# Mixer B's scan, the output projection and the MLP in one block, with a new order of the first projection jobs

## Chip, cores and metric

The kernel runs on one core of one Trainium2 chip. The metric is the device time of one execution in microseconds; lower is better. Engines are named as the profile does: PE (TensorE), PEld (its weight loads), DVE (VectorE), ACT (ScalarE), POOL (GpSimd), SP (SyncE, which issues nearly all DMAs).

## What is computed

A diffusion backbone with two layers serves 128 context tokens and 1024 latent tokens, d_model 1024, all in fp32. For each layer, cut to what matters here:

```python
sh1, sc1, gt1, sh2, sc2, gt2 = split(silu(cond) @ w_ada + b_ada, 6)     # cond: c or c_ctx
h = rms_norm(x, g_pre_mix) * (1 + sc1) + sh1
z = h @ w_in                       # columns for mixers A, B and C
out_a = attention(qa, ka, va)      # 6 heads, all latents and context
hn  = rms_norm(mlstm_forward + mlstm_backward, out_norm)      # mixer B, 4 heads, 64x64 state
out_b = sigmoid(o) * hn
out_c = neighbourhood_attention(qc, kc, vc)
x = x + gt1 * rms_norm(concat(out_a, out_b, out_c) @ w_out, g_post_mix)
h = rms_norm(x, g_pre_ffn) * (1 + sc2) + sh2
x = x + gt2 * rms_norm(square(relu(h @ w_up)) @ w_down, g_post_ffn)
```

The output tuple holds the new x of both groups, the context keys and values, and mixer B's final states.

## The kernel before, in words

Tokens lie in nine tiles of 128 (eight latent tiles, then the prompt), or three column groups `n` of 384 (`CW`). Products keep fp32 accuracy by splitting both factors into a rounded high part and a low part: ACT casts (`piece_high`, L2462 in the tail, L1483 in the projection), POOL subtracts for weights (`piece_low`, L2547, L1621), DVE subtracts for activations (`split_low`, L2571; `h_lo`, L1176), and PE makes three matmuls of each product (high x high, high x low, low x high). A weight piece is 128 x 1024; raw pieces come by DMA into a ring of three slots, `w_raw`. Each engine runs a program of its own, in the order written, and waits on semaphores; `act_step`, `dve_step` and `pool_step` wait for the engine's own last instruction.

**Sections.** A layer is four sections with a barrier of all engines and a clearing of semaphores between them: `project_and_attend` (input projection, mixer A), `mixer_c`, `mixer_b`, `tail` (output projection, residual, MLP). A section reuses memory: B's queries and keys lie where the high parts of columns 0 to 5 of the mixed output go, B's ring of modulation weights where their low parts go, and B's K, V, gates and work rows lie at the start of the free stack.

**The start (layer 0 only).** `first_scalar` squares each tile of x, POOL makes the roots, DVE scales, and PE transposes tile after tile (`first_tensor`, L1103), ACT and DVE copying back half a tile each. Behind the ninth tile PE multiplies the sixteen pieces of two modulation vectors (`mods.multiply_piece`, L444), each a 512 KB load into a ring of eight; SP may issue load `c` when piece `c - 8` has been used (L436). After the loads of w_ada come those of the first three pieces of w_in (L316), the constants, and the gate weights. Then ACT modulates and rounds the transposed x (`first_high(act, n)`, L1135 and L1140, eight blocks k for each group n), DVE makes the low parts and modulates every second block (L1174, L1176), and a job of piece 0 waits for every block's low part (`in_low`). ACT's order is: cast piece 0, group 0, cast piece 1, groups 1 and 2, cast the gate weights (L1568, 2176 columns; POOL makes their low part at L1635), and then the jobs.

**Jobs.** The input projection is a list of jobs `("piece", p, n)`, 24 matmuls each, p outer and n inner, then nine gate jobs behind piece 4, and so on. PE computes job q into bank q % 4. ACT evicts it (`evict`, L1495), and at job q + 1 PE transposes job q's columns (L1354) and ACT copies them back (L1545). PE waits for the eviction of job q before it turns it. After the third group of piece p, ACT casts piece p + 2.

**Mixer B.** 18 items (direction, tile), both directions in turn. For item i PE computes scores and a masked exponent, ACT takes the exponential (L2049) and scales the inter-chunk part (L2056), DVE weighs (L2116), PE applies to V (L1996), DVE finishes (L2123 to L2141); POOL gates and normalises a completed tile (L2076 to L2089) after ACT's square sums (L2041). The last two tiles are gated and normalised by DVE (L2152, L2156) after all items. In between PE multiplies the pieces of six (layer 0) or four (layer 1) modulation vectors, which SP streams (L436); ACT turns them into columns (L482, L485). SP then loads the first three pieces of w_out as six half loads (L333, L334), stores the final prompt states, waits for all of it and the block ends.

**Tail.** PE turns tiles 0 to 2 of B's output (`turn_b`, L2339, two transposes), ACT and DVE split all eight column blocks of a tile (`split_high`, `split_low`: columns 6 and 7 are B's, 0 to 5 those of A and C), and PE runs output steps `out(n, k)` for n of 3 and k of 8, 18 matmuls each (L2376 to L2378); after each of the first six it turns one more tile of B. SP loads three tiles of x (L2285) at step 2, then piece 3 and on, each as soon as its slot's low part has been made. Then come 48 groups of `up` and `down`, the MLP.

The functions that the diff touches:

## Time and profile before

| | us |
|---|---|
| median of 3 runs | 3305.88 (3305.64 to 3308.94) |
| the profiled execution, its own time | 3308.1 |
| its span, first to last instruction | 3306.2 |
| mean granted TensorE clock | 0.981 of full |

The page gives each engine's busy time over the span. A timeline row gives the start, the duration, the engine, the line of the kernel and the instruction with output and inputs; rows of the same kind that follow each other are merged, with their count. In brackets is how long the engine had stood idle and what released it. PE rows are modelled as pipelined, so neighbours overlap.

### The profile page before, as it was taken

The page shows a single profiled execution, that of the slowest core. Times are in us where ns is not written, and L with a number is a line of the kernel's source. Part 1 is how long each engine was busy: PE and PEld are TensorE (multiplying, and loading weights), DVE is VectorE, ACT ScalarE, POOL GpSimd, SP SyncE. Part 2 cuts the span into 40 slices and gives each one's busy share as a digit, 9 for nine tenths or more (in the row PEclk, how much of TensorE's full clock was granted, in tenths as well). Part 3 has the DMA queues.
Part 4 walks back from the last instruction along what each step waited for, and adds up shares of the span by engine and source line. Part 5 has one row for each costly group of instructions (what it writes and reads, how often), then busy time and mean ns, then how long its engine had stood idle before and what let it go on. Part 6 is the DMA issues. An engine that isn't in the chain of part 4 may idle for free. (4 is left out here: it accounts for less than half of the span.)

```text
span 3306.2 us, 50013 instructions
## 1 busy us (share of the span) xinstructions
PE 3142.2 (95%) x19554; PEld 2828.1 (86%) x19554; DVE 1340.9 (41%) x2213; ACT 1532.2 (46%) x3036; POOL 1494.5 (45%) x850
## 2 busy tenths in 40 slices
PE   5999999979999999999979999999799999999998
PEld 4999888757799989989979998987678999999997
DVE  4254477656611231141124435776665113113112
ACT  6223465555544554464442234655556444444443
POOL 2342001236755665565534320021576556556554
PEclk8999999989999999999989999999899999999999
DMA  6134402774534443444431253056554444344443
GB/s 231 40 90 118 119 17 92 234 253 153 164 123 128 145 139 125 147 140 127 141 99 46 83 137 95 17 160 205 156 181 132 128 147 144 125 128 160 129 126 121
DMA packets 359688, 433.33 MB, mean 131 GB/s; under 512 B 35512, under 2 KB 291272, under 8 KB 358944
## 3 DMA queue, kind: packets, MB, share of 16 engines
q1 hardware_dynamic: 359312, 430.01, 41.5%
q8 instruction: 157, 2.57, 0.3%
q14 instruction: 75, 0.61, 0.1%
q10 hardware_dynamic: 144, 0.13, 0.0%
HBM read 375.50 MB, written 54.58 MB: 130 GB/s over the span
## 5 line engine op out<-in xcount | busy, mean ns | idle before, releaser
L2547 POOL TENSOR_TENSOR w_lo<-w_raw,w_hi 128x1024 fp32r<-128x1024 f32 x432 | 1054.0, 2441 | 708.0 <-ACT w_hi L2462 708.0
L2462 ACT CAST w_hi<-w_raw 128x1024 fp32r<-128x1024 f32 x432 | 453.2, 1049 | 910.4 <-PE ps L2394 539.8
L2577 DVE TENSOR_TENSOR u_lo<-mix,u_hi 128x384 fp32r<-128x384 f32 x192 | 270.8, 1411 | 1187.2 <-ACT u_hi L2473 1187.2
L2392 PE MATMUL ps<-h_hi,w_hi 128*128 128x384 f32 x1536 | 518.2, 337 | 5.3 <-ACT mix L2469 5.3
L2394 PE MATMUL ps<-h_hi,w_lo 128*128 128x384 f32 x1536 | 517.5, 337 | 0.0
L2393 PE MATMUL ps<-h_lo,w_hi 128*128 128x384 f32 x1536 | 516.7, 336 | 0.0
L2409 PE MATMUL ps<-w_hi,u_hi 128*128 128x512 f32 x1128 | 445.7, 395 | 0.0
L2411 PE MATMUL ps<-w_hi,u_lo 128*128 128x512 f32 x1128 | 445.3, 395 | 0.0
L2410 PE MATMUL ps<-w_lo,u_hi 128*128 128x512 f32 x1128 | 444.5, 394 | 0.0
L1323 PE MATMUL ps<-h_hi,p_w_hi 128*128 128x384 f32 x960 | 332.9, 347 | 15.7 <-POOL p_w_lo L1621 9.2
L1325 PE MATMUL ps<-h_hi,p_w_lo 128*128 128x384 f32 x960 | 325.2, 339 | 0.0
L1324 PE MATMUL ps<-h_lo,p_w_hi 128*128 128x384 f32 x960 | 325.1, 339 | 0.0
L2392 PEld LDWEIGHTS ps<-h_hi,w_hi 128*128 128x128 f32 x1536 | 288.6, 188 | 14.3 <-issue 6.1
L2393 PEld LDWEIGHTS ps<-h_lo,w_hi 128*128 128x128 f32 x1536 | 288.8, 188 | 8.3
L2394 PEld LDWEIGHTS ps<-h_hi,w_lo 128*128 128x128 f32 x1536 | 288.7, 188 | 0.0
L2411 PEld LDWEIGHTS ps<-w_hi,u_lo 128*128 128x128 f32 x1128 | 211.4, 187 | 50.8
L1621 POOL TENSOR_TENSOR p_w_lo<-w_raw,p_w_hi 128x1024 fp32r<-128x1024 f32 x40 | 95.8, 2395 | 351.4 <-ACT p_w_hi L1483 351.4
L2410 PEld LDWEIGHTS ps<-w_lo,u_hi 128*128 128x128 f32 x1128 | 211.6, 188 | 42.3
L2409 PEld LDWEIGHTS ps<-w_hi,u_hi 128*128 128x128 f32 x1128 | 211.6, 188 | 42.2
L1323 PEld LDWEIGHTS ps<-h_hi,p_w_hi 128*128 128x128 f32 x960 | 182.7, 190 | 18.4 <-POOL p_w_lo L1621 13.5
L1324 PEld LDWEIGHTS ps<-h_lo,p_w_hi 128*128 128x128 f32 x960 | 182.8, 190 | 0.0
L1325 PEld LDWEIGHTS ps<-h_hi,p_w_lo 128*128 128x128 f32 x960 | 182.3, 190 | 0.0
(313 smaller groups left out, 5155.7 us busy)
## 6 DMA issues: line engine op xcount, KB each, us to landing
w_raw<-in_w_ffn_up SPq DMA_DIRECT2D x192, 512.0 KB, 4.1
w_raw<-in_w_ffn_down SPq DMA_DIRECT2D x192, 512.0 KB, 3.2
ring<-in_w_ada SPq DMA_DIRECT2D x80, 512.0 KB, 5.6
w_raw<-in_w_in SPq DMA_DIRECT2D x34, 512.0 KB, 3.8
out_y_sample<-x SPq DMA_DIRECT2D x32, 512.0 KB, 2.9
w_raw<-in_w_out SPq DMA_DIRECT2D x30, 512.0 KB, 3.3
x<-out_y_sample SPq DMA_DIRECT2D x24, 512.0 KB, 4.2
w_raw<-in_w_out SPq DMA_DIRECT2D x36, 256.0 KB, 5.1
```

Source lines behind the costliest of these rows:

```text
L1323: pe.matmul(bank(q, CW), wh[:, k, :], hi[:, k, cc], start=(k == 0), stop=False)
L1324: pe.matmul(bank(q, CW), wh[:, k, :], lo(n)[:, k, :], start=False, stop=False)
L1325: mm = pe.matmul(bank(q, CW), wl[:, k, :], hi[:, k, cc], start=False, stop=(k == KD - 1))
L2392: pe.matmul(ps[:, 6, 0:CW], wh[:, k, :], hi[:, k, cc], start=(k == 0), stop=False)
L2393: pe.matmul(ps[:, 6, 0:CW], wh[:, k, :], lo(n)[:, k, :], start=False, stop=False)
L2394: mm = pe.matmul(ps[:, 6, 0:CW], wl[:, k, :], hi[:, k, cc], start=False, stop=(k == KD - 1))
L2409: pe.matmul(ps[:, b, :], a, w_hi[:, s % 3, cc], start=first, stop=False)
L2410: pe.matmul(ps[:, b, :], a, w_lo[:, s % 3, cc], start=False, stop=False)
L2411: mm = pe.matmul(ps[:, b, :], a_lo, w_hi[:, s % 3, cc], start=False, stop=end)
L2462: act.copy(w_hi[:, i % 3, :], raw[:, i % 3, :]).then_inc(sem("piece_hi"), 1)
L2547: pool.tensor_tensor(w_lo[:, i % 3, :], raw[:, i % 3, :], w_hi[:, i % 3, :].bitcast(F32), ALU.subtract).then_inc(sem("piece_lo"), 1)
L2577: dve.tensor_tensor(u_lo[:, j % 2, m, :], square[:, i % 2, :], u_hi[:, j % 2, m, :].bitcast(F32), ALU.subtract).then_inc(sem("m_u_lo"), 1)
```

## The change

**The start, layer 0.** The wait for the conditioning moves ahead of the transposes, and the first three modulation pieces are multiplied after tiles 6, 7 and 8. Jobs 0 to 5 become pieces 0 and 1 in turn over the groups. `first_high` works on half a group (four blocks) and is called between the jobs; piece 1 is cast between the halves of group 0. POOL makes the low parts of four pieces ahead of that of the gate weights, which ACT casts at job 6. DVE rounds its constants after group 1.

**The seam, both layers.** `mixer_b` no longer opens a block and a section; it hands its engine programs to `mix_and_tail`, which runs them ahead of the tail's own in one block. Its work rows are placed by hand behind B's loaded data. Pieces 0 to 2 of w_out are cast and lowered, and columns 0 to 5 of tiles 0 to 2 split, between B's last items; B's own columns are split in separate steps, and its tiles are turned after output steps 2 to 6. The low parts' slots are used in the order 0, 2, 1.

```diff
@@ project_and_attend
+                if l == 0:
+                    jobs[0:6] = [("piece", p, n) for n in range(3) for p in range(2)]
@@ first_tensor
+                        pe.wait_ge(sem("cond_ready"), 1)
                         for t in range(NT):
...
                             mm.then_inc(sem("in_turned"), 1)
-                        pe.wait_ge(sem("cond_ready"), 1)
+                            if t >= 6:
+                                mods.multiply_piece(pe, t - 6)
                         for v in range(2):
                             for k in range(KD):
-                                mods.multiply_piece(pe, v * KD + k)
+                                if v * KD + k >= 3:
+                                    mods.multiply_piece(pe, v * KD + k)
@@ first_high
-                    def first_high(act, n):
-                        for k in range(KD):
+                    def first_high(act, n, part):
+                        for k in range(4 * part, 4 * part + 4):
@@ ScalarE, start
                             piece_high(0)
                             if l == 0:
                                 act.wait_ge(mods.sem("turned_taken"), 2)
-                                first_high(act, 0)
+                                first_high(act, 0, 0)
                             piece_high(1)
                             if l == 0:
-                                first_high(act, 1)
-                                first_high(act, 2)
-                            act.wait_ge(sem("og_loaded"), 16)
-                            act.copy(og_hi[:, :, :], og_raw).then_inc(sem("og_hi"), 1)
+                                first_high(act, 0, 1)
+                            else:
+                                gates_high()
                             for q, (kind, p, n) in enumerate(jobs):
+                                if l == 0 and q < 4:
+                                    first_high(act, 1 + q // 2, q % 2)
+                                elif l == 0 and q == 6:
+                                    gates_high()
                                 evict(q, kind, p, n)
@@ GpSimd, start
-                            piece_low(0)
-                            piece_low(1)
+                            before_gates = 4 if l == 0 else 2
+                            for p in range(before_gates):
+                                piece_low(p)
                             pool.wait_ge(sem("og_hi"), 1)
@@ mixer_b, ScalarE
+                                if i == nw - 2:
+                                    act.wait_ge(sem("b_keys_scaled"), nw - 2)
+                                    act.wait_ge(sem("first_out_loaded"), 6 * 16)
+                                    piece_high(0)
+                            split_high(0)
+                            split_high(1)
+                            split_high(2)
+                            if nw % per == 0 and nw // per - 1 in mods.columns:
+                                mods.take_turned(act, nw // per - 1)
+                            piece_high(1)
                             square_sums(nw - 2)
                             square_sums(nw - 1)
-                            if nw % per == 0 and nw // per - 1 in mods.columns:
-                                mods.take_turned(act, nw // per - 1)
@@ mixer_b, GpSimd
+                            pool.wait_ge(sem("b_applied"), nw - 2)
+                            piece_low(0)
+                            piece_low(1)
                             norm_output(nw - 3)
+                            pool.sem_inc(sem("b_inner_normed"), 1)
                             for i in (nw - 2, nw - 1):
                                 inverse_root(i)
@@ mixer_b, VectorE
+                            dve.wait_ge(mods.sem("piece_used"), mods.n * KD)
+                            for t in range(3):
+                                split_low(t)
                             finish(nw - 1)
...
+                            dve.sem_inc(sem("b_gated"), 1)
...
+                            dve.sem_inc(sem("b_outer_normed"), 1)
@@ mixer_b, SyncE
                             sp.wait_ge(sem("b_state_stored"), 8 * 16)
                             sp.wait_ge(mods.sem("gate_loaded"), 64)
-                            sp.wait_ge(sem("next_w_loaded"), 6 * 16)
+                            sp.wait_ge(mods.sem("turned_taken"), len(mods.columns))
+                            sp.wait_ge(sem("b_outer_normed"), 1)
@@ mix_and_tail
+                B_TURNS = {2: (0, 1), 3: (2, 3), 4: (4, 5), 5: (6, 7), 6: (8,)}
+                def low_slot(i):
+                    return (0, 2, 1)[i % 3]
...
+                            b_sync(sp)
                             for i in range(N_PIECES):
                                 load_piece(i)
@@ mix_and_tail, TensorE
                                     if k == 0:
                                         if h == 0:
                                             pe.wait_ge(sem("mix_lo"), t + 1)
+                                        if n == 0 and b == 4:
+                                            pe.wait_ge(mods.sem("turned_taken"), len(mods.columns))
...
+                                    elif k == 6 and h == 0:
+                                        pe.wait_ge(sem("mix_b_lo"), t + 1)
...
-                            for t in range(3):
-                                turn_b(t)
+                            b_tensor(pe)
+                            pe.wait_ge(sem("b_exp"), items)
+                            pe.wait_ge(sem("b_inter_scaled"), items)
+                            pe.wait_ge(sem("b_combined"), items - 1)
                             for n in range(3):
                                 for k in range(KD):
                                     out(n, k)
-                                    if n == 0 and k < 6:
-                                        turn_b(3 + k)
+                                    for t in B_TURNS.get(out_piece(n, k), ()):
+                                        turn_b(t)
@@ mix_and_tail, piece_high
+                                elif i == 2:
+                                    act.wait_ge(sem("b_applied"), items)
@@ mix_and_tail, piece_low
+                                elif i == 2:
+                                    pool.wait_ge(sem("b_gated"), 1)
@@ sections
-            mixer_b()
-            close_section()
-            open_section()
-            tail()
+            mix_and_tail()
             close_section()
```

## Rows read from the trace of the kernel before

**Rows 1.** Page, part 1: busy us (share of the span) and instructions.
```profile
PE 3142.2 (95%) x19554; PEld 2828.1 (86%) x19554; DVE 1340.9 (41%) x2213; ACT 1532.2 (46%) x3036; POOL 1494.5 (45%) x850
```

**Rows 2.** Timeline of the start: start us, us, engine, line, instruction, [idle before <-releaser].
```profile
25.67 5.08 SPq L436 DMA_DIRECT2D w_ada_first<-in_w_ada  x8
...
40.12 1.08 PE L444 MATMUL ps<-w_ada_first,condT 128*32 128x256 f32 x8 [0.24 <-DMA w_ada_first<-in_w_ada]
...
43.56 1.30 ACT L1135 ACTIVATE h_hi<-ring,modT 128x384 fp32r<-128x384 f32 x2
...
51.32 1.03 ACT L1483 CAST p_w_hi<-w_raw 128x1024 fp32r<-128x1024 f32 x1
...
60.03 1.85 ACT L1135 ACTIVATE h_hi<-rows_at_lo,modT 128x256 fp32r<-128x256 f32 x4
...
71.12 1.99 ACT L1568 CAST p_og_hi<-gate 128x2176 fp32r<-128x2176 f32 x1
...
94.05 0.49 ACT L1495 ACTIVATE p_work<-ps 128x384 f32<-128x384 f32 x1 [3.63 <-PE ps L1325]
```

**Rows 3.** Windows: engines' busy us, then granted clock, DMA share, GB/s.
```profile
26.00:27.00 1.00, 1.00 (x28) 0.58 (x20) 0.00 (x0) 0.00 (x0) 0.00 (x0) 1.00 0.46 64
...
64.00:66.00 2.00, 0.00 (x0) 0.00 (x0) 1.33 (x4) 1.97 (x5) 0.00 (x0) 0.64 0.74 169
```

**Rows 4.** Waits of TensorE, 46 to 100 us: total, times, longest.
```profile
PE ps L1354 <- ACT p_work L1495: 12.0, 1, 12.0
```

**Rows 5.** Timeline of the seam in layer 0.
```profile
722.10 0.60 SPq L334 DMA_DIRECT2D w_raw<-in_w_out  x1
...
731.92 0.43 DVE L2156 TENSOR_TENSOR mix<-hT,small 128x256 f32<-128x256 f32 x1 [0.97 <-POOL small L2083]
...
736.26 1.29 SPq L2285 DMA_DIRECT2D x<-in_x_sample  x3
...
741.29 0.78 PE L2376 MATMUL ps<-w_hi,h_hi 128*128 128x512 f32 x1
...
757.99 1.05 ACT L2462 CAST w_hi<-w_raw 128x1024 fp32r<-128x1024 f32 x1 [2.36 <-PE ps L2378]
...
779.81 1.56 ACT L2485 COPY y<-ps 128x512 f32<-128x512 f32 x3 [3.09 <-PE ps L2378]
```

**Rows 6.** Timeline of the seam in layer 1.
```profile
2349.27 1.20 ACT L2049 ACTIVATE b_exponents<-ps,b_columns 128x128 f32<-128x128 f32 x4
...
2364.70 0.77 PE L2376 MATMUL ps<-w_hi,h_hi 128*128 128x512 f32 x1
...
2403.21 1.56 ACT L2485 COPY y<-ps 128x512 f32<-128x512 f32 x3 [3.10 <-PE ps L2378]
```

**Rows 7.** DMA issues, 718 to 740 us: count, KB each, median us to landing.
```profile
w_raw<-in_w_out SPq DMA_DIRECT2D x6, 256.0 KB, 6.2
...
w_raw<-in_w_out SPq DMA_DIRECT2D x1, 512.0 KB, 4.3
```

**Rows 8.** Timeline rows for the prices of single instructions.
```profile
47.58 1.03 DVE L1176 TENSOR_TENSOR h_lo<-ring,h_hi 128x384 fp32r<-128x384 f32 x2
...
729.10 0.24 ACT L2041 ACTIVATE b_squares<-mix 128x64 f32<-128x64 f32 x1
...
729.21 1.19 POOL L2083 TENSOR_TENSOR small<-small,minus_half 128x4 f32<-128x4 f32 x1
...
729.33 2.03 ACT L485 ACTIVATE modT<-ps,mlp_mods_g_preT 128x2 f32<-128x2 f32 x8
...
754.70 2.39 POOL L2547 TENSOR_TENSOR w_lo<-w_raw,w_hi 128x1024 fp32r<-128x1024 f32 x1 [2.03 <-ACT w_hi L2462]
...
754.79 0.84 ACT L2456 CAST h_hi<-mix 128x768 fp32r<-128x768 f32 x1
...
755.66 2.25 DVE L2571 TENSOR_TENSOR h_lo<-mix,h_hi 128x768 fp32r<-128x768 f32 x1 [1.83 <-ACT h_hi L2456]
...
2350.26 1.02 ACT L2056 ACTIVATE b_inter<-ps,b_columns 128x65 f32<-128x65 f32 x4
```

More of the change, by code:

```diff
@@ L401, in __init__ @@
                         self.gpre = place[:, end:end + self.n * KD].rearrange("p (n k) -> p n k", n=self.n)
+                        self.gpost_at = end + self.n * KD
                     self.gates = [v for v in range(self.n) if vectors[v][1] in (2, 5)]
@@ L405, in __init__ @@
                     if self.gates:
-                        self.gpost = sb(f"{tag}_g_post_rows", [P, 2, self.QUARTER], own)
+                        self.gpost = place[:, self.gpost_at:self.gpost_at + 2 * self.QUARTER].rearrange("p (n q) -> p n q", n=2)
                 def sem(self, name):
@@ L1555, in queries_high, with gates_high @@
                                 high_parts(act, ps[:, 6 + i % 2, 0:384].rearrange("p (m n) -> p m n", m=3), q=queries(i)).then_inc(sem("a_q_high"), 1)
+                            def gates_high():
+                                act.wait_ge(sem("og_loaded"), 16)
+                                act.copy(og_hi[:, :, :], og_raw).then_inc(sem("og_hi"), 1)
                             if l == 0:
@@ L1640, in _ @@
                             pool.sem_inc(sem("b_gates_cleared"), 1)
-                            for p in range(2, NA + 2):
+                            for p in range(before_gates, NA + 2):
                                 piece_low(p)
@@ L1963, in mod_pieces, with tensor @@
                         return range(v * KD + cuts_[q], v * KD + cuts_[q + 1]) if v < mods.n else ()
-                    with nc.Block() as block:
-                        @block.tensor
-                        def _(pe):
+                    if True:
+                        def tensor(pe):
                             def scores(i):
@@ L2029, in _, with scalar @@
                             modulation(nw)
-                        @block.scalar
-                        def _(act):
+                        def scalar(act, piece_high, split_high):
                             def square_sums(i):
@@ L2409, in down @@
                                     pe.matmul(ps[:, b, :], a, w_hi[:, s % 3, cc], start=first, stop=False)
-                                    pe.matmul(ps[:, b, :], a, w_lo[:, s % 3, cc], start=False, stop=False)
+                                    pe.matmul(ps[:, b, :], a, w_lo[:, low_slot(s), cc], start=False, stop=False)
                                     mm = pe.matmul(ps[:, b, :], a_lo, w_hi[:, s % 3, cc], start=False, stop=end)
@@ L2426, in last_down @@
                                         pe.matmul(ps[:, 2 * i + h, :], a, w_hi[:, s % 3, cc], start=False, stop=False)
-                                        pe.matmul(ps[:, 2 * i + h, :], a, w_lo[:, s % 3, cc], start=False, stop=False)
+                                        pe.matmul(ps[:, 2 * i + h, :], a, w_lo[:, low_slot(s), cc], start=False, stop=False)
                                         mm = pe.matmul(ps[:, 2 * i + h, :], a_lo, w_hi[:, s % 3, cc], start=False, stop=(k == 1))
@@ L2530, in _ @@
                                     split_high(2 + s)
+                                for t in B_TURNS.get(s - 1, ()):
+                                    split_b_high(t)
                                 for u in range(18):
@@ L2614, in h_low @@
                                 dve.tensor_tensor(lo_tile(t), full[:, u % 2, :, :], hi[:, :, t * P:(t + 1) * P].bitcast(F32), ALU.subtract).then_inc(sem("h_lo"), 1)
-                            for t in range(3):
-                                split_low(t)
+                            b_vector(dve, split_low)
+                            dve.wait_ge(mods.sem("gate_loaded"), 64)
                             for s in range(STEPS):
@@ L2631, in _ @@
                                     split_low(2 + s)
+                                for t in B_TURNS.get(s - 1, ()):
+                                    split_b_low(t)
                                 for u in range(18):
```

85 lines of the change are left out of this document (46 added, 39 removed).

## The prediction

> **What bounds the kernel now.** I read the page first, then the core's waits, then the order of time around the places that the diff touches. TensorE is busy for 95% of the span [rows 1], so time can only come out of the few stretches in which it stands still, and the change aims at three: the start of the kernel, and in each of the two layers the seam between mixer B's scan and the output projection. At the start the last modulation weights reach TensorE at 40.12, though the eight loads of that vector were only issued from 25.67 on [rows 2]; DMA had just run dry, 64 GB/s in the microsecond from 26 [rows 3]. ScalarE then modulates the columns from 43.56: eight blocks of column group 0, the cast of weight piece 1 at 51.32, group 1, group 2 from 60.03, and at 71.12 the cast of the gate weights; only behind that come its evictions [rows 2]. TensorE finishes two jobs and waits 12.0 us for the first eviction [rows 4]; meanwhile its granted clock falls to half (0.64 in 64 to 66) [rows 3]. The sixth job's eviction starts at 94.05 [rows 2].
>
> At the seam of layer 0, B's last norm starts at 731.92; the block ends, and the first output matmul starts at 741.29. The wait of ScalarE that ends at 757.99 marks the end of output step 2 (pieces count from 0), and the one that ends at 779.81 the end of step 7 [rows 5]. In layer 1 the first output matmul is at 2364.70 and step 7 ends at 2403.21 [rows 6]. A step is 18 matmuls; five of them with three turns of B's tiles take 779.81 - 757.99 = 21.8 us, 4.3 each.
>
> **Part 1, modulation weights.** Three of the first vector's eight pieces are now multiplied between the last transposes of x, in gaps where TensorE waits for the next normed tile. The same matmuls run, none is added. What moves is the release of the ring: loads 8, 9 and 10 can be issued from about 22 instead of 25.67, so DMA does not run dry. The lower bound of the gain is what the dry stretch lost: 0.8 us in the one shown microsecond and somewhat less on either side, 2.4 in all as I estimate; the upper is the 3.6 us by which the first issue moves, and a little more from a full queue. I take 3.3. The first projection piece stands behind these weights in the same SP queue and comes earlier with them. Modulation then starts at 43.56 - 3.3 = 40.3, called S.
>
> **Part 2, order of the first jobs (layer 0 alone).** Pieces 0 and 1 now alternate over the column groups, and ScalarE evicts between half groups. Its path to the end of modulation: the two groups of latent columns 51.32 - 43.56 = 7.8 each, the mixed group 71.12 - 60.03 = 11.1 [rows 2], one weight cast 1.0, three evictions at 0.49 and two copies back of the same size: 7.8 + 7.8 + 11.1 + 1.0 + 2.5 = 30.2. VectorE's last low part and TensorE's last three matmuls add about 1.0, so job 4 (piece 0, group 2) ends at S + 31.2; a turn and job 5 take 4.5 more (evictions are 4.5 apart when TensorE is full: the 0.49 row waits 3.63 and has 0.4 of other work behind it). Job 5 ends at S + 35.7. Before it was 94.05 - 43.56 = 50.5. Gain 14.8. TensorE executes the alternate piece's jobs while ScalarE modulates, so the 12.0 us hole disappears and the half clock behind it too. What waits next is TensorE on ScalarE's modulation in group 2, for some 3 us.
>
> Nothing behind this may be late: the cast of gate weights, 1.99 [rows 2], moves to job 6 and has eight jobs of cover; GpSimd now lowers pieces 2 and 3 first, and its gate part is needed at job 15. SP issues the same loads; slot 0 of the raw ring is freed by the low part of piece 0 as before. VectorE rounds its constants after group 1, before the copy back of job 1 needs them. All of it costs nothing, with at least 15 us of jobs as cover. After job 5 TensorE is the bound, so I carry both gains through: 18.1.
>
> **Part 3, the seam.** It removes a block end per layer and splits columns of A and C before B's last norms. But it adds waits, and I follow each queue.
>
> ScalarE, layer 0: ahead of the last item's exponential it now waits for the six half loads of w_out. The last is issued at 722.10 + 0.60 [rows 5], and lands 6.2 later, 728.9 [rows 7]. Queued behind: cast 1.05 [rows 5], exponential 1.2 [rows 6], scaling 1.0, a row copy, four square sums at 0.24, three splits at 0.84, the turned scale row 2.03 [rows 8], and the cast of piece 1, which ends near 738.7. VectorE needs the exponential (731.0), weighs, finishes item 16 and splits low. A split beside GpSimd takes 2.25, and GpSimd's 2.39 lies over most of it; 384 columns alone take 0.52 (1.03 for two), so 768 should be 1.0 [rows 8]. GpSimd has nothing then, so I take 1.0: first output matmul at 735.1 instead of 741.29, 6 us earlier. The Trainium skill, GPSIMD Engine Reference, Specifications, has VectorE and GpSimd share SBUF interfaces and contend where a VectorE instruction has two SBUF inputs. By that rule, the trace agrees; with 2.25 for each split output would start 1.3 later, and the sum would not move, since what follows sets the time.
>
> What follows is GpSimd: low part of piece 1 from 738.7 to 741.1, norm of tile 15 (a root and a multiply, 2.1 as I estimate), two roots (1.5 each: the first's power runs from 729.21, and the multiply behind the second starts at 731.92), and only then the low part of piece 2, 746.2 to 748.6 [rows 5, 8]. Step 0 takes some 5.4, its first part at half clock, and step 1 waits for piece 1 until 741.1 and is done at 745.4, so TensorE stands 3 us. SP stands behind B's last norm, 746.6: three loads of x in 1.29 [rows 5], then piece 3, landing 4.3 after its issue [rows 7], so 752.8; cast and low part bring 756.4. That is the start of step 3; before it started just after 757.99. Gain 1.6 here. From there the tiles of B are turned in steps 2 to 6: seven turns are left instead of three, at 0.25 (half a matmul for each of two transposes) 1.0. In step 3 a turn waits for low parts behind 1.05 + 0.84 of ScalarE, two casts of a third of that width and three late VectorE splits of 2.25: about 2 us once, 0.3 later. Layer 0: 1.6 - 1.0 - 2.3 = -1.7, a loss.
>
> Layer 1: w_out landed long before, so nothing waits. The cast delays the exponential of 2349.27 [rows 6] by 1.05; the same chain gives a first output matmul at 2356 instead of 2364.70, piece 2 lowered at 2367.1, B normed at 2365.2, x loads and piece 3 landed at 2372.3, step 3 from 2376.0 against 2381.4 (2403.21 - 21.8). Gain 5.4 - 1.0 - 2.3 = 2.1.
>
> The seams' sum is +0.4. Their unknown is the overlap on GpSimd and SP: if no low part were late the full early starts would stay, 6.2 + 8.7 less 2.0 = +13; if each hole is 4 us deeper, -8.
>
> **Sum.** 14.8 + 3.3 + 0.4 = 18.5, against the profiled execution (3308.1 us, span 3306.2). That lies 2.2 over the median of 3305.88; the same stretch is saved from either: 3287.4.
>
> **Rivals.**
> 1. *The seams pay in full.* For it: the first output matmul really comes 6 to 9 earlier. Against it: GpSimd's queue and SP's wait on B's last norm. Time 3305.9 - 18.1 - 13 = 3275. Chance 0.12.
> 2. *Late weights and a fallen clock at the seams.* TensorE falls to half clock in the new holes: it did while idle from 62 to 66 [rows 3], and the hole ahead of step 3 is as long in layer 1. At four holes with some 1.5 each and the -8 bound half reached: 3287.4 + 6 + 4 = 3297. The Trainium skill, TensorE: Matmul & The Clock Gate, What's actually happening, says that the throttled state is the default and activity releases it. By that rule the early start at half clock buys less than its length; the trace agrees in that the clock was still half when the blocks changed. Chance 0.14.
> 3. *The start keeps its hole.* If job 4 is held by something else (piece 1 arriving late, since its landing follows piece 0's in the queue), the gain of part 2 halves: 3287.4 + 7.5 = 3295. A piece 1 landing later than S + 4 would have to show; the old cast of it at 51.32 waited for nothing. Chance 0.06.
> 4. *Slower.* One place: SP's wait for B's last norm ahead of x and all later w_out pieces. Each later piece passes ScalarE and GpSimd in order; if piece 3 landed over 9 us later than I have it in both layers (after 762 in layer 0), all of 18 would be gone; 13 later, as slow landings would make it if x and three pieces share the queue, gives 3306 + 8 = 3314. Landings of 4.3 speak against it. Chance 0.04.
> 5. *It does not do what it says* at the start (the waits make the alternating jobs run in the old time), with only the seams' 0.4: 3305. Chance 0.04.
>
> **How the numbers follow.** My forecast has 0.60. The range takes rival 1's edge and rivals 2 and 3: 3276 to 3299. 0.2% is 6.6 us, about what a measurement here can tell from no change; faster by more than that means under 3299.3: 0.60 + 0.12 + 0.12 + 0.05 = 0.89. Within: 0.07. Slower: 0.04.
>
> **What would show it.** The wait of 12.0 us gone; six jobs evicted by about 76 instead of 94; last modulation piece by 37; granted clock not at half any more from 64 on. At the seams: the first output matmul 6 to 9 us earlier after B's scan, then holes of about 3 us ahead of steps 2 and 3, ScalarE idle ahead of the last exponential in layer 0 for about 10 us, none in layer 1. The prediction is wrong if job 5 ends later than 80, or if steps 2 and 3 follow without a hole, or if the seams take more than 5 us away.

## The result, and the profile after

The changed kernel takes 3300.64 us (median of 12 runs, 3296.22 to 3305.5) beside 3306.1 for the kernel before (12 runs): ratio 0.998, 95% interval 0.9971 to 0.9989. It is 0.2% faster; I had forecast 3287.4 with a range up to 3299, so the time lies above the range. The profiled execution took 3299.1, its span is 3297.3 against 3306.2: 8.9 saved. Medians and ratios are over fast runs: one run of the kernel before, beside the last experiment below, took 5368.65 at a granted clock of 0.637 and is left out.

The timeline of the start in the changed kernel, to be read against [rows 2]:

```profile
22.05 7.00 SPq L437 DMA_DIRECT2D w_ada_first<-in_w_ada  x8
...
37.54 0.87 PE L445 MATMUL ps<-w_ada_first,condT 128*32 128x256 f32 x8 [0.73 <-DMA w_ada_first<-in_w_ada]
...
40.74 1.30 ACT L1141 ACTIVATE h_hi<-ring,modT 128x384 fp32r<-128x384 f32 x2
...
76.29 0.49 ACT L1502 ACTIVATE p_work<-ps 128x384 f32<-128x384 f32 x1 [2.71 <-PE ps L1332]
```

The windows of the two stretches of [rows 3] (engines' busy us, then granted clock, DMA share, GB/s):

```profile
26.00:27.00 1.00, 1.00 (x24) 0.63 (x20) 0.00 (x0) 0.00 (x0) 0.00 (x0) 1.00 1.02 402
...
64.00:66.00 2.00, 2.00 (x15) 1.96 (x14) 0.91 (x3) 2.00 (x5) 0.00 (x0) 1.00 0.99 214
```

And all waits of TensorE from 46 to 100 us, where 12.0 stood in one piece [rows 4]:

```profile
PE ps L1330 <- DVE h_lo L1182: 2.2, 4, 0.8
```

DMA no longer runs dry in the first window, the last modulation piece comes 2.6 earlier (37.54 for 40.12), modulation starts 2.8 earlier, the sixth job is evicted at 76.29 instead of 94.05, the hole of 12.0 is gone and the clock is whole in the second window. The start gives 17.8; forecast 18.1.

Then the seam of layer 0, which was [rows 5]. SP's queue and the engines in order of time:

```profile
697.54 1.91 SPq L437 DMA_DIRECT2D ring<-in_w_ada  x2
...
702.75 0.68 SPq L334 DMA_DIRECT2D w_raw<-in_w_out  x1
...
712.16 1.04 ACT L2519 CAST w_hi<-w_raw 128x1024 fp32r<-128x1024 f32 x1 [13.34 <-DMA w_raw<-in_w_out]
713.12 1.14 ACT L2068 ACTIVATE b_exponents<-ps,b_columns 128x128 f32<-128x128 f32 x4
...
718.22 0.77 PE L2427 MATMUL ps<-w_hi,h_hi 128*128 128x512 f32 x1 [0.80 <-DVE h_lo L2627]
...
729.27 2.34 POOL L2604 TENSOR_TENSOR w_lo<-w_raw,w_hi 128x1024 fp32r<-128x1024 f32 x1
729.41 2.48 DVE L2189 TENSOR_TENSOR mix<-hT,small 128x256 f32<-128x256 f32 x1 [1.25 <-POOL small L2109]
731.67 0.50 PE L2427 MATMUL ps<-w_hi,h_hi 128*128 128x512 f32 x1 [2.23 <-POOL w_lo L2604]
732.04 0.33 SPq L2328 DMA_DIRECT2D x<-in_x_sample  x1
...
741.01 1.04 ACT L2519 CAST w_hi<-w_raw 128x1024 fp32r<-128x1024 f32 x1 [16.80 <-DMA w_raw<-in_w_out]
...
744.54 0.79 PE L2427 MATMUL ps<-w_hi,h_hi 128*128 128x512 f32 x1 [7.97 <-POOL w_lo L2604]
...
751.82 0.77 PE L2386 MATMUL ps<-ident_sb,mix 128*128 128x128 f32 x4 [1.36 <-DVE h_lo L2632]
...
771.04 1.07 ACT L2542 COPY y<-ps 128x512 f32<-128x512 f32 x2 [2.77 <-PE ps L2429]
```

Read it from below. Step 7 ends at 771.04, only 8.8 ahead of 779.81 [rows 5], where 19.8 had been in hand at the start of B's scan (17.8 from the start of the kernel and 2.0 picked up on the way, which the kernel with the new start alone does not have). TensorE stands 7.97 ahead of step 3; the chain behind it is a low part, a cast, and a load: ScalarE waited 16.80 for piece 3. SP could issue that load only after three loads of x, and those only after B's last norm, which itself took 2.48 beside GpSimd's low part. ScalarE's other long wait, 13.34, is the one ahead of the last exponential.

To compare seams of different executions I count from each layer's first score matmul of B's scan (630.61 and 2268.17 before, 610.81 and 2256.24 after). The columns are the first output matmul, the first of step 3, and ScalarE's first copy of the finished sums. This is my own count over the traces, not a view of the profile:

```
                               layer 0                      layer 1
                     first out  step 3  step 7 ends   first out  step 3  step 7 ends
before                 110.7    127.3     149.2         96.5     113.1     135.0
after                  107.4    133.7     160.2         89.4     112.3     138.8
new start only         108.8    125.4     147.3         97.6     114.2     136.1
part 1 only            112.7    129.3     151.2         97.6     114.2     136.0
seams only             107.4    133.7     160.2         88.2     111.1     137.6
x behind               107.3    125.4     149.8         88.2     104.5     128.9
wait kept, x behind    104.8    126.5     154.5         88.2     107.0     133.4
w_out early             99.9    126.1     152.6         90.4     113.4     139.8
turns first            106.9    132.9     157.5         90.8     113.7     137.9
exponential first      104.0    128.7     155.2         88.5     111.3     137.8
low part 2 later       106.6    130.8     158.8         88.3     109.1     135.6
x behind, w_out early  101.2    120.9     144.7         90.6     106.8     131.2
all repairs            105.7    122.0     144.8         89.9     105.9     128.7
same, w_out in layer 0 102.3    118.7     141.5         89.5     105.5     128.3
```

Each row is one execution, and executions of one code differ. "before", "new start only" and "part 1 only" run the same instructions in these stretches: 147.3 to 151.2 in layer 0, 135.0 to 136.1 in layer 1. "after" and "seams only" share theirs, and "all repairs" and "same, w_out in layer 0" share those of layer 0, where they are 3.3 apart. All of this lies ahead of the first output matmul. From there to the end of step 7 the three old seams take 38.5 each, in both layers and within 0.1. The two new ones take 52.8 and 52.7 in layer 0, and 49.4 each in layer 1. So a difference behind the first output matmul can be read to some tenths, one ahead of it in layer 0 only where it exceeds some 4. Against "before" the change costs 11.0 in layer 0 and 3.8 in layer 1.

### The profile page after: what moved, and what is told of

The parts are those of the page before. It is cut to its first block and busy times, and to the rows that moved or that the text cites. A ratio compares the mean times of both kernels' runs of the same rounds, so it can differ in the third digit from the quotient of the medians.

```text
span 3297.3 us, 49987 instructions
## 1 busy us (share of the span) xinstructions
PE 3136.8 (95%) x19554; PEld 2822.5 (86%) x19554; DVE 1344.9 (41%) x2213; ACT 1531.7 (46%) x3036; POOL 1497.0 (45%) x850
```

## The experiments

Each was timed beside the kernel before on the same chip, in four runs or more.

**Start alone and seams alone.** The kernel before with parts 1 and 2 of the diff, and with all the rest of it.

> The kernel before with parts 1 and 2 of the change alone (modulation weights between the transposes, new order of the first jobs in layer 0); the seams are the old ones. Theory: the start gained what was forecast (17.7 in the trace of the changed kernel at 89 us against 18.1), some 2 more come by drift up to the seam of layer 0, and the new seams gave 11 back there and 2 in layer 1. Then this kernel takes about 3306 - 18 = 3288, and the first output matmul of layer 0 comes about 18 to 20 earlier than 741.29, with the distance from there to the end of step 7 (38.5) as before. Rival: the gain of the start is lost at that seam in any form, since the loads ahead of it queue up in the DMA when everything comes 18 earlier; then 3296 to 3301, and the seam of layer 0 is longer than before here too.

> The kernel before with part 3 alone (scan, output projection and MLP in one block, columns of A and C split ahead); the start is the old one. Theory: the seams cost 9 to 13 by themselves: 3315 to 3319, with TensorE idle about 8 us ahead of output step 3 in layer 0 and 6.5 in layer 1. Rival, my forecast's own sum for the seams: they gain 0.4, so 3306. Rival by the early arrival (the seam only loses because the start came 18 earlier): 3306 or less as well.

Measured 3288.88 (before 3304.7; ratio 0.995, 0.9938 to 0.9963) and 3317.93 (ratio 1.0034, 1.0022 to 1.0047). The traces put TensorE 17.1 earlier behind the start in the one, and in the other 10.9 later behind the seam of layer 0 and 10.2 behind both. The two parts hardly touch each other: -17.1 and +10.2 give -6.9, and the whole change has -8.9 in its trace; in medians -15.8 and +13.2 give -2.6, and the whole has -5.5. In the seams-only kernel TensorE waits 7.9 ahead of step 3 although its start is the old one:

```profile
PE ps L2413 <- POOL w_lo L2590: 7.9, 1, 7.9
PE ps L2372 <- DVE h_lo L2618: 1.5, 2, 1.3
```

Both rivals fall: the gain of the start isn't lost at the old seam, and the seam loses without an early start.

**The wait and the loads of x.**

```
-    sp.wait_ge(mods.sem("turned_taken"), len(mods.columns))
-    sp.wait_ge(sem("b_outer_normed"), 1)
...
     for i in range(N_PIECES):
         load_piece(i)
-        if i == 2:
+        if i == 5:
+            sp.wait_ge(mods.sem("turned_taken"), len(mods.columns))
+            sp.wait_ge(sem("b_outer_normed"), 1)
             for u in range(3):
                 load_x(u)
```

> The changed kernel, but SP's wait for B's last norm and the three loads of x stand behind output piece 5 instead of ahead of piece 3. Theory: piece 3 was late for two reasons, SP stood at that wait until B was normed and three loads of 512 KB went ahead of it (1.27 each at some 400 GB/s). With both gone, piece 3 lands before step 2 ends; the holes ahead of step 3 (7.97 in layer 0, 6.5 in layer 1) and the half clock behind them (some 2 each) vanish, less 1 to 3 for turns that now wait: 3300.6 - 16 = 3285, within 3 of it. Rival: the loads land late whatever their order, because slots, casts and low parts are handed on one after the other; then piece 3 would still arrive within 3 us of where it did and the time falls by 4 at most, to 3297.

Measured 3280.5 (before 3304.7; ratio 0.9925, 0.9912 to 0.9937), a larger gain than the 3285 expected, whose margin was 3. SP issues piece 3 right behind piece 0's low part, x 16 us later:

```profile
718.41 15.63 SPq L337 DMA_DIRECT2D w_raw<-in_w_out  x3
734.14 1.37 SPq L2326 DMA_DIRECT2D x<-in_x_sample  x3
```

and all that TensorE still waits for from 735 to 780, where the changed kernel has 8.0, 1.5 and 0.8, is

```profile
PE ps L2386 <- DVE h_lo L2632: 0.9, 2, 0.7
PE ps L2427 <- ACT y L2542: 0.8, 1, 0.8
```

Step 7 ends 10.4 earlier in layer 0 and 9.9 in layer 1. No wait for x shows up there: it is first added at 770.0, 36 us after SP issued it. With no load ahead of them, the three pieces take 3.3 from issue to landing (median), where they took 7.6 behind x in the changed kernel.

To split the two reasons, only the loads of x moved (`if i == 2` becomes `if i == 5`, the waits stay ahead of piece 3):

> The changed kernel with only the three loads of x moved behind output piece 5; SP's wait for B's last norm stays ahead of piece 3. It splits what the run with both moved gained (8.2 to 10.3 at each seam in its trace). Theory: both reasons count. The loads of x ahead of piece 3 are three times 0.43 of SP's time and three times 1.27 of transfer, so without them piece 3 lands 5 earlier, step 3 starts about 5 earlier in each layer, and half of its half clock remains: 3300 - 10 = 3290, within 2. Rival 1: the wait is all of it, since the queue serves the small remainder anyway: 3298 to 3300. Rival 2: the three loads of x are all of it: 3281.

Measured 3293.69 (before 3305.76; ratio 0.9961, 0.9948 to 0.9975): between the rivals, but above the 3290 expected, within 2: the loads of x are worth less than I thought. In layer 1 three executions start their output at the same 88.2: step 7 ends at 137.6 with the seams as changed, at 133.4 with x moved, at 128.9 with the wait moved as well. So there the three loads are 4.2 and the wait 4.5. In layer 0 the first output matmul came 2.6 earlier in this execution, so I count from that matmul: 52.8 with the seams as changed, 49.7 with x moved, 42.5 with both, which makes 3.1 for the loads and 7.2 for the wait. Over both layers that is about 7.4 and 11.7, and the ratios say the same, 6.3 and 11.9. Both reasons count, and the wait is the larger one.

**What GpSimd and VectorE do to each other.** `pool.wait_ge(sem("b_gated"), 1)` ahead of the low part of piece 2 becomes `pool.wait_ge(sem("b_outer_normed"), 1)`.

> The changed kernel, but GpSimd takes the low part of output piece 2 only when VectorE has finished B's last norm (a wait on another count, nothing else). It measures what the two engines do to each other: VectorE's last 256-column norm took 2.5 beside GpSimd's low part and 0.43 alone. Theory: alone it takes 0.43 again, SP is released 2 earlier, and so are x and piece 3, while the low part of piece 2 starts 0.7 to 1 later, in front of a step that waits for it; the hole ahead of step 3 shrinks by 2 in each layer: 3300.6 - 3 = 3297.5. Rival: the norm is long for another reason (its operands, or the wait inside it) and stays at 2.5; then the time rises by 1 to 5 with the later low part: 3304.

```profile
726.11 0.43 DVE L2189 TENSOR_TENSOR mix<-hT,small 128x256 f32<-128x256 f32 x1 [3.08 <-POOL small L2109]
727.78 0.42 DVE L2189 TENSOR_TENSOR mix<-hT,small 128x256 f32<-128x256 f32 x1 [1.25 <-POOL small L2109]
```

The second norm takes 0.42 instead of 2.48 once GpSimd stands still; the median is 3296.56 (before 3305.86; ratio 0.9971, 0.996 to 0.9982), and in layer 1 step 3 starts 2.0 earlier than in the seams-only kernel, whose output starts at the same 88.2, though piece 2 is lowered later. In layer 0, counted from the first output matmul, step 3 starts 2.1 earlier too (24.2 for 26.3), but 1.5 of it is lost again by the end of step 7. The contention is shown by this pair of rows: same instruction, same operands, only the neighbour changed. That the kernel is faster for it is shown by the traces and not by time, since the interval overlaps with the changed kernel's (0.9971 to 0.9989).

**Late output weights in layer 0.**

```
     for c in range(3, mods.n * KD):
+        if c == mods.n * KD - 2:
+            for k in range(3):
+                load_output_weights(sp, k, sem("first_out_loaded"))
         mods.load(sp, c)
...
-    for k in range(3):
-        load_output_weights(sp, k, sem("first_out_loaded"))
```

> The changed kernel, but the six half loads of output pieces 0 to 2 are issued ahead of the last two modulation pieces instead of behind them; the state stores stay where they are. The DMA engines stand nearly idle from 695 to 700 (share 0.29) because the last two loads wait for ring slots. Theory: the output weights use that gap; the last modulation piece reaches TensorE at about 702 instead of 706.6, ScalarE no longer stands 13 us ahead of the last exponential, and the first output matmul of layer 0 comes about 7 earlier than 718.2; the rest follows: 3300.6 - 7 = 3294. In layer 1 nothing changes. Rival: the DMA queue carries the same bytes in the same time, so that what the output weights win the modulation pieces lose: 3299 to 3301. Rival on the far side: the last modulation pieces come later by the 6 us of the half loads and hold up the scan: 3304.

Measured 3296.47 (before 3304.7; ratio 0.9979, 0.9968 to 0.999): by time alone not told apart from the changed kernel. The trace says why: layer 0 wins what was expected (first output matmul 7.5 earlier, end of step 7 too, 7.7), but a part is lost in layer 1 (139.8 against 138.8), where I had expected nothing. The last modulation pieces now come behind the output weights, and TensorE waits for them in layer 1 (from 2315 to 2330, where the changed kernel has no such row):

```profile
PE ps L445 <- DMA ring<-in_w_ada: 1.8, 2, 1.1
```

The same wait stands in layer 1 of the two other kernels that have the edit there (1.9 and 1.0) and in none without it, so the wait comes of the edit. What it costs at the end isn't shown: the first output matmul, 90.4, lies among those of kernels without the edit (88.2 to 90.8).

**The exponential ahead of the cast** (`if i == nw - 2` becomes `if i == nw - 1` in front of ScalarE's wait for the first output weights):

> The changed kernel, but ScalarE casts output piece 0 behind the last item's exponential and scaling instead of ahead of them. Theory: in layer 0 ScalarE stood 13.3 us for piece 0's load with the last exponential queued behind it, so that the last item, the first output matmul and B's last norm were all tied to that load; now B's last item runs during the wait, and the first output matmul comes 2 to 3 earlier than 718.2, B's norm some 2 as well: 3300.6 - 3 = 3298. In layer 1, where the load waits for nothing, the exponential comes 1.1 earlier and piece 0's low part up to 2 later: 0. Rival: the cast's place costs nothing in layer 0, because piece 0's load is what everything needs anyway, and in layer 1 the later low part of piece 0 costs 2: 3302.

Measured 3296.08 (before 3305.86; ratio 0.9977, 0.9967 to 0.9988). ScalarE now runs the last item during the wait:

```profile
696.94 1.15 ACT L2068 ACTIVATE b_exponents<-ps,b_columns 128x128 f32<-128x128 f32 x4
698.58 0.93 ACT L2075 ACTIVATE b_inter<-ps,b_columns 128x65 f32<-128x65 f32 x4 [0.49 <-PE ps L2011]
...
709.56 1.04 ACT L2519 CAST w_hi<-w_raw 128x1024 fp32r<-128x1024 f32 x1 [4.91 <-DMA w_raw<-in_w_out]
```

First output 3.4 earlier and step 7 ends 5.0 earlier in layer 0. Not all of that is the edit: the output weights landed 1.9 earlier after the scan's start in this execution (99.5 for 101.4). Counted from the cast of piece 0 to the end of step 7, the stretch is 55.7 instead of 58.9, so 3.1 is the edit's, as expected. In layer 1 step 7 ends 1.0 earlier, which is inside the spread. By time this kernel isn't told apart from the changed one either. The rival's 2 of loss did not come.

**B's turned tiles first** (in each step the two lines that split B's tiles change places with the two that split the next tile of A and C, on ScalarE and VectorE).

> The changed kernel, but in each output step ScalarE and VectorE split B's turned tiles ahead of the next tile of A and C, not behind it. Theory: after step 3 a turn waits for the low part of the pair before it, which stands behind a split of 768 columns and its 2.5 us; steps 3 to 7 take 26.5 in both layers against 21.8 before. With the order changed the turns' waits (1.5 in layer 0, 1.2 in layer 1) go: 3300.6 - 2.5 = 3298. Rival: the longer stretch is not the turns' order but half clock in step 3 and the late slots behind it; then the stretch stays at 25.5 or more and the time at 3300.

Measured 3298.34 (before 3305.86; ratio 0.9982, 0.9973 to 0.9991), which the changed kernel's own interval takes in: no verdict by time. In the trace the turns' waits are gone from both layers, and step 3 to the end of step 7 takes 24.6 and 24.2 instead of 26.5, a little more than expected; what else is in the stretch (below) stays.

**Part 1 of the start alone.**

> The kernel before with part 1 alone: three modulation pieces multiplied between the last transposes of x, everything else as before. Theory: the forecast's 3.3 for it (the trace of the changed kernel has modulation start 2.8 earlier, 40.74 against 43.56), and TensorE's hole of 12.0 ahead of the first eviction is as long as before: 3306 - 3 = 3303, the sixth job evicted at 91. Rival: the old order of the first jobs hides or eats it, since ScalarE's path is bound there by the arrival of weight piece 1 and not by its own start; then 3305 to 3306.

Measured 3304.03 (before 3305.76; ratio 0.9995, 0.9986 to 1.0004): inconclusive by time. In its trace modulation starts at 40.38, the sixth job is evicted at 90.06 (4.0 earlier) and the hole is as it was:

```profile
PE ps L1357 <- ACT p_work L1498: 12.0, 1, 12.0
```

So of the 17.1 to 17.8 of the start, 4.0 is part 1 (forecast 3.3) and 13 to 14 part 2 (forecast 14.8); with the 2.8 that modulation came earlier in the changed kernel's own trace, part 2 is 15.0.

**Repairs together.** First x behind and the output weights early, then all four (with the exponential and the turns), then the same with the output weights early in layer 0 alone (`if l == 0 and c == mods.n * KD - 2`).

> The changed kernel with both repairs: x and SP's wait for B's last norm behind piece 5, and the six half loads of output pieces 0 to 2 ahead of the last two modulation pieces. Alone they took some 18.7 and 2.7 to 5 off the time. Theory: they act on different waits (piece 3's landing; the landing of the last modulation piece and of piece 0), so the sum holds: 3280.5 - 5 = 3275.5, and both the old kernel and the changed one are beaten by 25 to 30. Rival: with the output started earlier, low parts on GpSimd become the bound of steps 2 to 7, and half of the second gain is given back: 3278.

> The changed kernel with four repairs: x and SP's wait behind piece 5, the first output weights ahead of the last two modulation pieces, ScalarE's cast of piece 0 behind the last exponential, and B's turned tiles split first. Theory: the first two gave 20.7 in their joint trace (first output matmul of layer 0 at 712.3). The cast behind the exponential gave 5 in layer 0 where piece 0 landed at 712; with that load at 704.7 the last item still waits about 5 for it, so 2 to 4 are left to gain in layer 0 and 0 to -1 in layer 1; the turns' order has 0.4 and 0.9 of waits left to take. Sum 3279 - 3 = 3276. Rival: GpSimd's low part of piece 0 and VectorE's splits, which share time, bound the first output matmul whatever comes ahead: 3279 or more.

> The version with all four repairs, but the first output weights go ahead of the last two modulation pieces in layer 0 alone; in layer 1 they stay behind them. There the earlier loads did harm: nothing waits for the output weights in layer 1, while the last modulation piece came later and the last items of B's scan started at 77.4 after the scan's start instead of 75.2, in both kernels that had the edit (76.5 with all four repairs). Theory: layer 1 gets these 1.4 to 2.2 back and layer 0 stays as it is: 3277.9 - 2 = 3276, and in the trace the first output matmul of layer 1 is 88.5 after the scan's start instead of 89.9. Rival: the 2 are spread of the transfers and not the edit; then 89.9 again and 3278.

Measured 3279.92 (before 3305.86; ratio 0.9928, 0.9915 to 0.994), 3277.88 (before 3305.76; ratio 0.9912, 0.9898 to 0.9925) and 3276.14 (before 3307.6; ratio 0.9908, 0.9891 to 0.9925). The first pair doesn't add up in time: x alone had 3280.5. In the trace layer 0 is 5.1 better than with x alone and layer 1 2.4 worse, with the wait for modulation pieces just found; 3279.92 is above both the 3275.5 that I expected and the rival's 3278.

With all four the end of step 7 in layer 0 did not come the 2 to 4 earlier that I expected (144.8 against 144.7). Two things took the gain. TensorE waited 6.0 for a modulation piece against 3.8 in the first pair. And two of the repairs get in each other's way. With the exponential first, ScalarE's copy of the last modulation row stands ahead of the cast of output piece 0, and with the output weights early it is this copy that ScalarE waits for, not the weights. So the cast starts at 713.83, where it started at 704.73 in the first pair:

```profile
712.59 0.37 ACT L472 COPY mlp_mods_rows<-ps 128x256 f32<-128x256 f32 x1 [9.37 <-PE ps L453]
...
713.83 1.03 ACT L2520 CAST w_hi<-w_raw 128x1024 fp32r<-128x1024 f32 x1
```

VectorE then splits beside GpSimd's low part of piece 0 (4.23 for the three splits, where they took 2.70), as the rival had it, and the first output matmul comes 5.7 after that copy instead of 3.3. Behind it the repairs give what they should: 39.2 to the end of step 7 instead of 43.5.

The last version has the smallest median, but its distance from the one before lies inside the intervals. What I had named as its sign did not come: the first output matmul of layer 1 is at 89.5, nearer to the rival's 89.9 than to 88.5, and layer 0, which should have stayed, ends 3.3 earlier with the same code. So whether the output weights should go early in layer 1 stays open. All three beat the kernel before by 26 to 32 in medians. They beat the changed one by 21 to 25 in medians taken on different chips, and by 17 to 24 going by the ratios.

## Why the prediction missed

**The start was right.** The order of the evictions, the end of the hole, the whole clock and "six jobs evicted by about 76" came as worked out: 18.1 forecast, 17.8 in the trace, 17.1 in the experiment. The two terms came within 2 us each. TensorE's waits in group 2, some 3 in the forecast, are 2.2, on VectorE's low parts. Rivals 3 and 5 are out.

**The sum of the seams was wrong.** I had a gain of 0.4 and it is a loss of 14.8 between each scan's start and the end of step 7 (11.0 and 3.8), 15.2 worse, where the median is 13.2 over the forecast. (The trace has only 8.9 saved where the start less the seams' loss would leave 3.0. The other 5.9 came elsewhere, 2.0 ahead of layer 0's scan, 3.2 between the seams and 0.7 behind them; the cause stays open.) The mechanisms were those that I named, an earlier first output matmul (3.3 and 7.2, where I had 6.2 and 8.7), then holes ahead of steps 2 and 3, then turns in a queue; four of their sizes were off, and all four on the same side. The first three are the start of step 3, forecast 1.6 earlier than before in layer 0 and 5.4 in layer 1, measured 6.4 later and 0.8 earlier: 8.0 and 4.6 worse.

- *Landing of piece 3.* I took 4.3 from [rows 7], a single 512 KB load, which SP had issued 2.2 us behind the last of x. Here it follows the three loads of x at once and has two more pieces behind it. From the end of B's norm (731.89) to ScalarE's cast (741.01) it is 9.1 in layer 0 where I had 6.2, 2.9 too little; in layer 1, where I had 7.1, it is 7.6. (My own terms, 1.29 for the issues and 4.3 for the landing, add up to 5.6 in both layers; the 0.6 and 1.5 on top have no source in the prediction.) Rival 4 named this wait of SP and slow landings; it needed piece 3 over 9 late in both layers, and it was 8 and 4.6. The 4.3 that I held against it was that one load. With x and the wait out of the way the kernel gained 18 to 20, more than the forecast was off, since the forecast held a part of this delay too.
- *VectorE's last norm beside GpSimd.* I gave it its lone duration. Beside a low part it takes 2.48 instead of 0.43: 2.05 too little in both layers. I had weighed the contention only for the column splits ahead of the first output matmul, as a price on that matmul and not on what VectorE does behind them. In layer 0 GpSimd was idle beside them, and three took 2.69, as forecast. In layer 1 they took 4.86, and B's last item finishes 1.9 later than with the 3.0 that I took. The rows of layer 1:

```profile
2344.49 4.86 DVE L2627 TENSOR_TENSOR h_lo<-mix,h_hi 128x768 fp32r<-128x768 f32 x3
...
2354.88 2.50 DVE L2189 TENSOR_TENSOR mix<-hT,small 128x256 f32<-128x256 f32 x1 [1.25 <-POOL small L2109]
...
2365.01 1.04 ACT L2519 CAST w_hi<-w_raw 128x1024 fp32r<-128x1024 f32 x1 [11.46 <-DMA w_raw<-in_w_out]
```

  The Trainium skill, GPSIMD Engine Reference, Specifications, has GpSimd share its SBUF interfaces with VectorE and contend with VectorE instructions that have two SBUF inputs; the norm has two, and the trace agrees, 2.48 beside GpSimd and 0.43 alone.
- *Output weights in layer 0.* I had the last half load landing at 728.9, 709.1 when 19.8 is taken off for the earlier scan; the cast starts at 712.16, 3.1 later, so that the first output matmul is 3.3 earlier than before and not 6.2: 2.9. SP issued that load 0.5 later than forecast, at 703.43, and it landed 8.7 behind its issue, not 6.2, the median of six. This term is the least certain of the four, as one code's first output matmul moves by up to 4 in layer 0 (108.8 to 112.7).
- *Steps 3 to 7.* Forecast 3.3 longer than the 21.8 of before, measured 26.5: 1.4 too little in each layer. Of the turns' part, 2.3 for their waits in the forecast, 1.9 and 2.3 went when the order of the splits was changed. What I left out is the clock in step 3, in rival 2 but not in the sum. Behind the hole the matmuls of step 3 start 0.43 apart, at half clock, then 0.23, at the full one:

```profile
746.84 0.63 PE L2429 MATMUL ps<-w_hi,h_lo 128*128 128x512 f32 x1
747.27 0.63 PE L2427 MATMUL ps<-w_hi,h_hi 128*128 128x512 f32 x1
...
748.44 0.39 PE L2428 MATMUL ps<-w_lo,h_hi 128*128 128x512 f32 x1
748.67 0.40 PE L2429 MATMUL ps<-w_hi,h_lo 128*128 128x512 f32 x1
```

Seven at the slow pace are 7 x 0.2 = 1.4, my own estimate from these rows. The windows have the start of step 3 in the changed kernel (first row, clock 0.53), where TensorE had just stood 7.97, and in the one with x behind (second row, clock 1.00), where it had not stood:

```profile
744.00:748.00 4.00, 3.46 (x9) 2.74 (x10) 4.00 (x2) 2.69 (x5) 4.00 (x3) 0.53 0.37 131
```

```profile
738.00:742.00 4.00, 4.00 (x21) 3.28 (x20) 4.00 (x2) 2.33 (x4) 3.88 (x2) 1.00 0.98 391
```

The start of step 3 is late by 2.9 (weights) + 2.05 (norm) + 2.9 (landing) = 7.9 of 8.0 in layer 0, and by 1.9 (splits) + 2.05 + 0.5 = 4.5 of 4.6 in layer 1. Over both layers the misses are 4.1 (norm), 3.4 (landing), 2.9 (weights), 1.9 (splits) and 2.8 (steps 3 to 7), 15.1 of 15.2. So the step that failed is the sum of the seams as a whole: the first four of these terms were sized from rows without the neighbours that the new order gives them, and the half clock in step 3 was put at nothing. No one of them explains the miss.

**The rivals.** Rival 2 comes nearest (late weights and a fallen clock, 3297); rival 4 has the right place. None of the five has the time. The range was too narrow on that side: I had bounded the seams at -8, by holes that are each 4 us deeper, while the working of layer 0 alone held three landing and contention terms that each could miss by 2 to 3 the same way, since each later one waits for the one before.

**The signs that I gave.** "Wrong if the seams take more than 5 away" is what happened. The 12.0 wait gone and ScalarE idle ahead of the last exponential in layer 0 (13.3 for about 10) and not in layer 1 came true. The first output matmul was 3.3 and 7.2 earlier, for 6 to 9. The hole ahead of step 2 was 2.2 and 1.5, and the one ahead of step 3 was 7.97 and 6.5, where I had written about 3 for both.

## What to carry to other kernels

When an engine is let in early, follow the scarcest thing it will ask for next and look at what stands ahead of that in its queue. Here SP held three loads that nobody needed for another 40 us, and a wait that only these loads needed, ahead of the piece on which TensorE would stand; moving those few lines was worth more than the whole change. Take a landing from a load with the same neighbours ahead of it, not from a lone one. An instruction that shares its time with another engine's gets the duration of such a neighbour, and not the lone one. Repairs that gain alone can stand in each other's way: look for the wait that each of them moves. And where a chain is followed through four engines, widen the range for terms that add up with one sign.

## What the runs showed of the hardware

- A VectorE instruction on 256 columns with two SBUF inputs took 0.43 alone and 2.48 beside GpSimd's subtraction of 1024 columns, and the splits of 768 columns 0.9 alone (2.69 for three) and 2.52 beside it.
- While output pieces were loaded as two halves of 64 partitions, the DMA engines were as busy as with whole pieces at little over half the rate. Windows of the changed kernel, 705 to 710 with half loads, the last modulation piece and the small packets of the stored states, and 735 to 740 with x and whole pieces:

```profile
705.00:710.00 5.00, 1.75 (x16) 0.57 (x16) 0.00 (x0) 0.00 (x0) 0.00 (x0) 0.68 0.99 229
...
735.00:740.00 5.00, 1.57 (x9) 1.06 (x7) 0.00 (x0) 0.00 (x0) 0.00 (x0) 1.00 1.01 395
```

  The small packets aren't the reason: in the kernel before, the share is 1.04 at 239 GB/s from 723.5 to 726, where only 37 of 183 packets are under 512 bytes. No run here loads those pieces in another shape, so what the halves cost in time stays open. The Trainium skill, DMA: Bandwidth & Descriptors, Rules for kernel authors, has two transfers to disjoint partition halves serialize, as both are spread over the same 16 engines. The full share with half loads in flight fits that; the order of their packets isn't shown here.
